# Gate products in three rounded-fp32 passes, as one block per attention step

## The diff under test

Every gate matmul becomes three fp32r passes, with hi and lo parts of weights and of hT. ScalarE makes `wg_hi`, in two rotating buffers; GpSimd writes `wg_lo` over the raw weights in the ring. hT_hi and hT_lo now stay until the gates are done, so the latent queries and keys move to other places. Each attention step does scores, transposes and values, and then its share of the gates in one block, and the gates end three steps earlier (step 43 of 52). The latent stage's order changes on TensorE, ScalarE and GpSimd; w_oa and w_ob are loaded later and into other slots, w_o earlier; the split of the first attention's output moves into the steps 24 to 33; the wait for the last head's output moves from the first to the second half of the first output product. The scratch for dynamic DMA is set to 2,048 bytes. The diff, cut:

```diff
-        qkT = at("qkT", [P, 2 * BH, T], F32, 64 * K)
+        qT_b = at("qT_b", [P, BH, T], F32, 112 * K)
+        kT_b = at("kT_b", [P, BH, T], F32, 48 * K)
...
-        oab_hi = at("oabT_hi", [P, 2, 4, T], F32R, 112 * K)
+        ob_hi = at("obT_hi", [P, 4, T], F32R, 112 * K)
         oab_lo = at("oabT_lo", [P, 2, 4, T], F32R, 128 * K)
-        WAB = [3, 0]
+        WAB = [0, 2]
...
-        wo_hi = [at("w_o_hi0", [P, KD, 512], F32R, 32 * K), at("w_o_hi1", [P, KD, 512], F32R, 0)]
+        wo_hi = [at("w_o_hi0", [P, KD, 512], F32R, 48 * K), at("w_o_hi1", [P, KD, 512], F32R, 0)]
...
+        wg_hi = small("w_gate_hi", [P, 2, KD, P], F32R)
+        oa_hi = small("oaT_hi", [P, 4, T], F32R)
+        oab_hi = (oa_hi, ob_hi)
...
+        wg_lo = [at(f"w_gate_lo{s_}", [P, KD, 512], F32R, 16 * s_ * K) for s_ in (0, 2)]
...
-        GATES_END = STEPS - 5
+        GATES_END = STEPS - 8
...
+        OA_SPLIT = [24, 27, 30, 33]
+        WAB_EARLY = [NU, NU + 2]
...
+        def gate_raw(q):
+
+            s_, col_, _, _, z_, _ = gate_job(q)
+            cols_ = slice(col_, col_ + P)
+            return slot(s_).rearrange("p (k n) -> p k n", k=KD)[:, :, cols_], wg_lo[z_][:, :, cols_]
...
-                    sp.wait_ge(pj, 2 * TT)
-
-                    oa = w_oa[l].rearrange("(g j d) n -> g d j n", g=2, j=4)
-                    load("woa", *[(k_view(3, 1024, 0, 4)[g * AD:(g + 1) * AD], oa[g]) for g in range(2)])
...
-                    load("wob", (k_view(0, 1024, 0, 4), w_ob[l].rearrange("(k p) n -> p k n", p=P)))
-                    sp.wait_ge(sc, NU)
+                    oa = w_oa[l].rearrange("(g j d) n -> g d j n", g=2, j=4)
+                    load("woa", *[(k_view(0, 1024, 0, 4)[g * AD:(g + 1) * AD], oa[g]) for g in range(2)])
+                    sp.wait_ge(gates_ps, JOBS)
+                    load("wob", (k_view(2, 1024, 0, 4), w_ob[l].rearrange("(k p) n -> p k n", p=P)))
...
+                    def gate_hi(q):
+                        raw, _ = gate_raw(q)
+                        if q % 4 == 0:
+                            act.wait_ge(w_in_dma[("g0", "g2", "g1", "g3")[q // 4]], 16)
+                        if q >= 2:
+                            act.wait_ge(gates_ps, q - 1)
+                        act.activation(wg_hi[:, q % 2, :, :], raw, ACT.Copy).then_inc(wg_h, 1)
...
+                        if i in (9, 10):
+                            gate_hi(i - 9)
...
                     mla_rows(1)
                     gate_tanh(0)
+                    gate_hi(2)
                     mla_T(0)
                     mla_rows(2)
-                    gate_tanh(1)
                     mla_T(1)
                     mla_rows(3)
+                    gate_tanh(1)
+                    gate_hi(3)
                     gate_tanh(2)
+                    gate_hi(4)
+                    mla_T(2)
                     gate_tanh(3)
-                    mla_T(2)
+                    gate_hi(5)
                     mla_T(3)
...
-                        if oab_done == 0:
-                            act.wait_ge(gates_ps, JOBS)
+                        if oab_done == 4:
+                            act.wait_ge(sc, NU)
...
+                            if done + 1 < JOBS:
+                                gate_hi(done + 1)
+                        if s in OA_SPLIT:
+                            oab_split()
...
+                        if s in WAB_EARLY:
+                            wab_split(WAB_EARLY.index(s))
+                        if s > GATES_END + 1 and oab_done < 7:
...
-                        slot_, col, _, _, _, b = gate_job(q)
-                        if q % 4 == 0 and k == 0:
-                            pe.wait_ge(w_in_dma[("g0", "g2", "g1", "g3")[q // 4]], 16)
+                        _, _, _, _, _, b = gate_job(q)
+                        _, lo = gate_raw(q)
                         if k == 0:
+                            pe.wait_ge(wg_h, q + 1)
+                            pe.wait_ge(wg_l, q + 1)
...
-                        w = slot(slot_).rearrange("p (k n) -> p k n", k=KD)
-                        ins = pe.matmul(b[:, :], w[:, k, col:col + P], hT[:, k, :],
-                                        start=k == 0, stop=k == KD - 1)
+                        pe.matmul(b[:, :], wg_hi[:, q % 2, k, :], hT_hi[:, k, :], start=k == 0, stop=False)
+                        pe.matmul(b[:, :], wg_hi[:, q % 2, k, :], hT_lo[:, k, :], start=False, stop=False)
+                        ins = pe.matmul(b[:, :], lo[:, k, :], hT_hi[:, k, :], start=False, stop=k == KD - 1)
...
                     mla(2)
-                    gate(1)
+                    for k in range(KD // 2):
+                        gate_matmul(KD + k)
                     mla_T(1)
                     mla(3)
+                    for k in range(KD // 2, KD):
+                        gate_matmul(KD + k)
                     gate(2)
+                    mla_T(2)
                     gate(3)
-                    mla_T(2)
                     mla_T(3)
...
-                        for part in range(3):
-                            if part == 0 and s < 16 and s % 2 == 0:
-                                scores_A(s)
-                            if part == 0 and 16 <= s < NU:
-                                scores_B(s)
-                            if part == 1 and 0 <= s - 2 < NU:
-                                transposes(s - 2)
-                            if part == 2 and s % 2 and 0 <= s - 5 < NU:
-                                values(s - 5)
-
-                            before = GATE_DONE[s - 1] if s else 0
-                            until = before + -(-(GATE_DONE[s] - before) * (part + 1) // 3)
-                            while done < until:
-                                gate_matmul(done)
-                                done += 1
+                        if s < 16 and s % 2 == 0:
+                            scores_A(s)
+                        if 16 <= s < NU:
+                            scores_B(s)
+                        if 0 <= s - 2 < NU:
+                            transposes(s - 2)
+                        if s % 2 and 0 <= s - 5 < NU:
+                            values(s - 5)
+                        while done < GATE_DONE[s]:
+                            gate_matmul(done)
+                            done += 1
...
-                            pe.wait_ge(oe, 8)
                             pe.wait_ge(ge, JOBS)
                         if m >= 2:
                             pe.wait_ge(mg, m - 1)
                         pe.wait_ge(wab_h, m + 1)
                         pe.wait_ge(wab_l, m + 1)
                         for z in range(2):
+                            if m == 0 and z == 1:
+                                pe.wait_ge(oe, 8)
...
+                        if s - 1 in OA_SPLIT or s > GATES_END + 2 and oab_done < 7:
+                            oab_rest()
...
+                    def gate_lo(q):
+                        raw, lo = gate_raw(q)
+                        pool.wait_ge(wg_h, q + 1)
+                        pool.tensor_tensor(lo, raw, wg_hi[:, q % 2, :, :].bitcast(F32), ALU.subtract).then_inc(wg_l, 1)
...
+                        if i == 9:
+                            gate_lo(0)
+                    gate_lo(1)
+
+                    def qk_rstd(tt):
                         pool.wait_ge(p2_ss, tt + 1)
                         r = st1[:, :, :].rearrange("p a b -> p (a b)")[:, 16 * tt:16 * tt + 16]
                         rstd(r, r, 16, QK).then_inc(p2_rs, 1)
-
+                    qk_rstd(0)
+                    qk_rstd(1)
+                    gate_lo(2)
+                    qk_rstd(2)
+                    gate_lo(3)
+                    qk_rstd(3)
+                    for q in range(4, JOBS):
+                        gate_lo(q)
...
-    nc = bacc.Bacc("TRN2", target_bir_lowering=False, num_devices=1)
+    nc = bacc.Bacc("TRN2", target_bir_lowering=False, num_devices=1, dynamic_dma_scratch_size=2048)
```

More of the change, by code:

```diff
@@ L349, in trunk @@
         wo_ps, xw = sem("wo_ps"), sem("x_mixed")
+        wg_h, wg_l = sem("w_gate_hi_ok"), sem("w_gate_lo_ok")
         f_sq, f_rs, h2_ok, h2t_ps, h2T_ok, lg_ps, h2_dma = (sem(n) for n in (
@@ L595, in mla_T @@
                             act.wait_ge(p2_tp, 4 * tt + b + 1)
-                            act.activation(qkT[0:QK, 4 * b:4 * b + 4, tt * P:(tt + 1) * P],
+                            act.activation((qT_b, kT_b)[b // 2][0:QK, 4 * (b % 2):4 * (b % 2) + 4, tt * P:(tt + 1) * P],
                                            bank[4 + (4 * tt + b) % 3][0:QK, :].rearrange("p (h q) -> p h q", h=4),
@@ L687, in oab_split @@
                         z, k = divmod(oab_done, 4)
-                        if oab_done == 0:
-                            act.wait_ge(gates_ps, JOBS)
+                        if oab_done == 4:
+                            act.wait_ge(sc, NU)
                         act.wait_ge(oe, 4 + k + 1 if z else 4)
-                        act.activation(oab_hi[:, z, k, :], oab[:, z, k, :], ACT.Copy).then_inc(oab_h, 1)
```

(24 more changed lines are left out.)

## The program it belongs to

```python
def mixer_block(x, ...):
    h = rmsnorm(x, attn_norm)
    proj = h @ w_in
    qa, ka, va, cq, ckv, kpe, glog = jnp.split(proj, cuts, axis=-1)
    ...
    ya = sliding_window_attention(qa, ka, va, a_sinks, rel_table) @ w_oa
    qb = (rmsnorm(cq, q_a_norm) @ w_qb).reshape(Bsz, S, B_HEADS, B_QK_DIM)
    kv = (rmsnorm(ckv, kv_a_norm) @ w_kvb).reshape(Bsz, S, B_HEADS, NOPE_DIM + B_V_DIM)
    ...
    yb = causal_block_attention(qb, kb, vb) @ w_ob
    gates = jax.nn.sigmoid((glog + b_gate).astype(jnp.float32)).astype(x.dtype)
    ga, gb = gates[..., :D_MODEL], gates[..., D_MODEL:]
    return (ga * ya + gb * yb) @ w_o
```

## Where the time went without the edit

| | |
|---|---|
| median of three runs | 1446.7 us (1446.51 to 1447.09) |
| the profiled execution | 1447.07 us, span 1445.3 us |
| TensorE matmul busy | 1195.6 us (83%) |
| VectorE busy | 557.3 us (39%) |
| ScalarE busy | 447.9 us (31%) |
| GpSimd busy | 379.3 us (26%) |
| gate matmuls (L919), both layers | 253.4 us busy in 512 records |
| mean granted TensorE clock | 0.93 |

### Its profile

One profiled execution on the slowest core, in us unless ns is written; L12 is line 12 of the kernel. 1 busy time (PEld: TensorE's weight loads), 2 busy tenths in 40 slices (PEclk: granted clock), 3 DMA queues, 4 the chain that ended last, 5 costly groups with the idle time before them and its releaser, 6 DMA issues. The chain is left out here.

```text
span 1445.3 us, 16624 instructions
## 1 busy us (share of the span) xinstructions
PE 1195.6 (83%) x5340; PEld 678.7 (47%) x5340; DVE 557.3 (39%) x1147; ACT 447.9 (31%) x1080; POOL 379.3 (26%) x484
## 2 busy tenths in 40 slices
PE   5589999989985998887529899999899679877882
PEld 3474445547773433333228645445577634333330
DVE  5245673348423221111164367533582412121123
ACT  4113353352120332322232145534521113232230
POOL 4431100007402332222236220000362033323321
PEclk9799999999995999999959999999999779999996
DMA  6440301121056999999562211101302669999995
GB/s 193 138 106 0 117 2 57 58 82 55 3 203 247 411 409 411 412 412 410 226 229 92 59 58 59 59 1 59 117 19 102 252 248 410 411 412 411 412 396 202
DMA packets 90010, 287.62 MB, mean 199 GB/s; under 512 B 16957, under 2 KB 22164, under 8 KB 80720
## 3 DMA queue, kind: packets, MB, share of 16 engines
q1 hardware_dynamic: 74384, 263.35, 47.8%
q0 software_dynamic: 10880, 16.82, 3.2%
q10 hardware_dynamic: 4672, 6.53, 1.3%
HBM read 280.88 MB, written 24.64 MB: 211 GB/s over the span
## 5 line engine op out<-in xcount | busy, mean ns | idle before, releaser
L1176 PE MATMUL bank<-ring,xeT 128*64 128x512 f32 x1024 | 250.7, 633 | 66.3 <-DMA ring<-w_exp_up_dram 63.0
L919 PE MATMUL bank<-hT,ring 128*128 128x512 f32 x512 | 253.4, 603 | 2.4 <-ACT gate_tanh L589 1.6
L1176 PEld LDWEIGHTS bank<-ring,xeT 128*64 128x64 f32 x1024 | 86.1, 144 | 223.8 <-issue 223.8
L1605 DVE TENSOR_TENSOR gu<-bank,gu_half 64x512 f32<-64x512 f32 x64 | 43.7, 683 | 378.7 <-ACT gu_half L754 378.7
L1196 PE MATMUL bank<-ring,heT 128*64 128x512 f32 x512 | 124.0, 601 | 9.2 <-issue 3.7
L1677 POOL TENSOR_TENSOR w_oab_lo<-ring,w_oab_hi 128x512 fp32r<-128x512 f32 x32 | 46.1, 1461 | 301.9 <-ACT w_oab_hi L679 301.9
L754 ACT ACTIVATE gu_half<-bank 64x512 f32<-64x512 f32 x64 | 38.0, 594 | 272.3 <-PE bank L1176 272.3
L919 PEld LDWEIGHTS bank<-hT,ring 128*128 128x128 f32 x512 | 83.9, 191 | 64.2 <-issue 58.7
L1695 POOL DMA_INDIRECT gathered<-h_rows,cur_gather x72 | 75.5, 1049 | 61.6 <-POOL cur_gather L1692 61.6
L1703 POOL DMA_INDIRECT y_rows<-y_expert,cur_scatter x64 | 65.7, 1027 | 56.6 <-POOL cur_scatter L1700 55.7
L1405 DVE TENSOR_REDUCE unit_stats<-bank 128x1 f32<-128x128 f32 (+3 forms) x64 | 31.5, 492 | 125.2 <-PE bank L978 125.2
(11 more groups left out here) (195 smaller groups left out, 2031.3 us busy)
## 6 DMA issues: line engine op xcount, KB each, us to landing
ring<-w_exp_gate_dram SPq DMA_DIRECT2D x64, 1024.0 KB, 18.0
ring<-w_exp_up_dram SPq DMA_DIRECT2D x64, 1024.0 KB, 22.7
ring<-w_exp_down_dram SPq DMA_DIRECT2D x64, 1024.0 KB, 22.0
ring<-w_in_dram SPq DMA_DIRECT2D x12, 2048.0 KB, 7.9
ring<-w_o_dram SPq DMA_DIRECT2D x4, 2048.0 KB, 11.7
y_loaded<-y_rows SPq DMA_DIRECT2D x8, 1024.0 KB, 7.9
ring<-w_oa_dram SPq DMA_DIRECT2D x4, 1024.0 KB, 9.8
ring<-w_ob_dram SPq DMA_DIRECT2D x2, 2048.0 KB, 8.2
```

The costliest lines, as they stand in the source:

```text
L919: ins = pe.matmul(b[:, :], w[:, k, col:col + P], hT[:, k, :], start=k == 0, stop=k == KD - 1)
L1176: ins = pe.matmul(bank[2 + j % 2][n * SLOTS:(n + 1) * SLOTS, :], xeT[:, j % 2, c, n * SLOTS:(n + 1) * SLOTS], w[:, n * 4 + c], start=c == ...
```

## Forecast, written ahead of the run

The prediction took TensorE to bound the kernel where the change acts, so shorter gate matmuls shorten the stage until another engine's chain takes over. Its terms summed to about 15 us a layer, 30 in all, giving 1417 us, range 1403 to 1434.

## Measured

The edit cost 0.97% of the run time.

The changed kernel takes 1461.3 us (median of four runs, 1460.35 to 1462.67) against 1446.89 us for the kernel before on the same chip: a ratio of 1.0097, with a 95% interval of 1.0080 to 1.0115. It is about 14 us slower. The profiled execution spans 1461.1 us, 15.8 us more than before.

The account below looks back on a forecast made before the run.

Parts of the forecast that it names:

- Three passes are 0.17 us shorter than one fp32 matmul, 16.3 us a layer in attention: Attention: three rounded passes hold TensorE 0.69 us against 0.86 for a plain gate matmul; 96 gate matmuls save 16.3 us a layer.
- 3 for the tail: End of attention: the tail after the last gate grows by three steps at the softmax chain's pace, an estimated 3 us lost.
- 2.5 for the split made earlier: First output product: it no longer waits for all 3.11 us of VectorE's subtractions, as one half is split earlier; 2.5 us won.
- A VectorE operation that overlaps GpSimd took 1.26 and not 0.69 us, which may cost 2 us a layer: Both layers: new splits run mostly beside TensorE, but VectorE operations overlapping GpSimd lengthen, perhaps costing 2 us a layer.
- The VectorE chain keeps most of what the latent stage's gates free: Latent stage: 32 gate matmuls would free 5.4 us, but TensorE already idles there, so VectorE's chain keeps most of it.
- If the splits pace the stage, 1452 us: Rival, chance 0.07 of slower: VectorE's chain stretches, gates wait for low parts; 48 us lost against 43 saved gives 1452 us.
- GpSimd's first split stands ahead of the reciprocal roots, 1 us: Latent stage: GpSimd's first gate split runs ahead of the reciprocal roots the stage waits for, costing 1 us.
- About 15 us a layer: Whole kernel: the sum of all gains and losses, about 15 us a layer, 30 us in all.

## Afterwards

### Why the prediction was wrong

The prediction was 1417 us, and the change made the kernel slower, 1461.3 against 1446.9 us. The main cause of the loss is that GpSimd's 32 new splits of the gate weights stop VectorE on a path that has no slack: with the splits replaced by fills that read no memory, the changed kernel took 1432.5 us, 28.8 us less, and its latent stage 60.5 and 60.8 us in place of 69.8 and 71.5. The second cause is the one block of gate matmuls per step: put back into three parts, it took 1452.6 us, 8.7 us less. With both undone it took 1426.1 us, 20.6 us less than the kernel before, where the prediction had 30.

- **"Three passes are 0.17 us shorter than one fp32 matmul, 16.3 us a layer in attention": right in kind, too large.** The second attention became 11.6 us a layer shorter. With both causes undone, the two attentions together took 143.2 us in each layer against 155.4, so 12.2 us less, where the sum had 15.8 (16.3 less 3 for the tail, plus 2.5 for the split made earlier). The gap is in the first attention: with both causes undone it took 47.7 us against 48.7. It holds 34 gate products now in place of 32, and at 0.86 us for a plain product and 0.69 for three passes some 4 us should have come free (an estimate: 32 times 0.86 less 34 times 0.69), but TensorE's busy time fell by 1.9 us only, and its idle time grew by 0.9. What holds that stage is not shown.
- **"A VectorE operation that overlaps GpSimd took 1.26 and not 0.69 us, which may cost 2 us a layer": this step failed, in size and in place.** The 1.26 us was read as the price of an overlap. It was 0.69 us and the remainder of the GpSimd tile that was running. The right price, where GpSimd has started first, is the remainder of its operation, up to nearly the whole 2.35 us: 2.14 to 2.22 us on each of four instructions, 8.7 us a layer in the latent stage, 1.1 in the first attention and 8.9 in the second, 18.7 us a layer against the 2 booked. With fills for the splits the latent stages lost 9.2 and 10.7 us. The part above 8.7 came with more TensorE time: it idled less, and its granted clock went from 0.89 and 0.86 back to 0.93.
- **"The VectorE chain keeps most of what the latent stage's gates free": right, and its weight was missed.** The prediction said so, and then booked 1 us for GpSimd's first split and 2 us a layer for all its overlaps with VectorE. With fills for the splits the stage took 60.8 us, still 0.9 more than before, although TensorE's busy time in it was 3.2 us less. A stage whose chain runs through VectorE has no room for work that stops VectorE.
- **The block was not priced at all.** The prediction took from a stretch of the second attention, where TensorE was busy 25.82 of 26.00 us, that shorter gates shorten the stage, and put the new place of the gates at nothing. There the block did cost nothing: alone in the kernel before, it made the second attention 1.6 us shorter. The loss was in the first attention, where TensorE had been busy 47.5 of 48.7 us because gates lay between the scores and the transposes, in the gap in which VectorE does maxima and normalising. With the block alone this stage grew by 4.4 us a layer and the kernel by 7.0 us.
- **"If the splits pace the stage, 1452 us": this rival, given a chance of 0.07, was right in its first half.** It named VectorE's chain stretched by the splits, which happened, and gate jobs waiting for their low parts, which did not: TensorE's waits hold no entry for them. Its price was half of 96 us of splits. They took 78.8 us, and cost 28.8. That 1452 us is near the 1461.3 measured is in part luck, as the block, which it left out, added 8.7.
- **"GpSimd's first split stands ahead of the reciprocal roots, 1 us": it cost less.** The first layer's latent stage began 0.3 us later, and GpSimd stood idle for 3.5 to 11.8 us before each of the latent stage's roots, so no root waited there behind a split.
- **"About 15 us a layer":** the terms that are named, 16.3 less 3, plus 2.5, less 1 and 2, add up to 12.8. The rest could only come from the latent stage, for which no gain was stated and none was measured.

### What to carry to other kernels

When work moves to GpSimd, list VectorE's operations with two inputs in SBUF that can start while it runs, and charge each the rest of the GpSimd operation; it costs little where VectorE has slack, as in the second attention here, where VectorE was stopped for 8.9 us a layer, and fills, which took away 6 us of that, made the stage 1.0 us shorter. Where one engine looks saturated, ask what its filler covers before moving the filler: a stage can be 97% busy and still owe that to the place of every matmul in it. A single stretched operation in an old trace tells that two engines meet; its price shows only when its start is laid beside the start and end of the other engine's operation.

### What the runs showed of the hardware

- GpSimd reading SBUF stopped a two-input VectorE operation that started after it, for the remainder of its own run less 0.13 to 0.14 us: 1.76 us became 3.90 to 3.94, and 0.42 became 2.56 to 2.63. GpSimd filling the same tile left 1.76 at 1.76.
- Where VectorE's operation had started 0.29 us ahead, it kept its 0.69 us, and the split took 2.65 us, where one beside which no VectorE operation had started took 2.35.
- The stop also hit VectorE's multiplication by one value a row, which has one SBUF tensor input: beside a split of 2.38 us the 128x256 form took 2.08 us, where it takes 0.35 alone.

```profile
985.58 2.38 POOL L1687 TENSOR_TENSOR w_gate_lo<-ring,w_gate_hi 128x1024 fp32r<-128x1024 f32 x1 [5.11 <-ACT w_gate_hi L577]
986.03 2.08 DVE L1453 TENSOR_SCALAR probs<-probs,unit_stats 128x256 f32<-128x256 f32 x1
989.82 0.35 DVE L1453 TENSOR_SCALAR probs<-probs,unit_stats 128x256 f32<-128x256 f32 x1
```

- This multiplication was stopped by fills too, which read nothing. In the kernel with fills the same form took 0.62 us when it started 0.47 us into a fill of 0.95 us:

```profile
253.26 0.95 POOL L1687 MEMSET w_gate_lo<- 128x1024 f32 x1 [5.41 <-ACT w_gate_hi L577]
253.73 0.62 DVE L1453 TENSOR_SCALAR probs<-probs,unit_stats 128x256 f32<-128x256 f32 x1
257.52 0.35 DVE L1453 TENSOR_SCALAR probs<-probs,unit_stats 128x256 f32<-128x256 f32 x1
```

- Its 128x512 form took 1.27 us and not 0.49 beside a fill of 0.96 us that started 0.03 us after it, so the order of starts in the trace does not decide such a near tie.

- VectorE's reductions over the second attention's scores, which read PSUM, kept 0.69, 0.56, 0.42 and 0.29 us beside splits.
